# A decoder layer with a product-key expert FFN: weights behind their own dots, and the choice of experts in four parts

### What does this kernel compute?

```python
def peer_ffn(h, w_pq, sub_keys, u, v):
    q = (ht @ w_pq).reshape(T, PEER_HEADS, 2, PEER_DKEY // 2)
    s = jnp.einsum("thpd,hpnd->thpn", q, sub_keys, preferred_element_type=jnp.float32)
    s1, i1 = lax.top_k(s[:, :, 0], PEER_TOPK)          # 16 of 128 keys
    s2, i2 = lax.top_k(s[:, :, 1], PEER_TOPK)
    cand_s = (s1[..., :, None] + s2[..., None, :]).reshape(T, PEER_HEADS, PEER_TOPK * PEER_TOPK)
    cand_i = (i1[..., :, None] * PEER_NKEYS + i2[..., None, :]).reshape(...)
    top_s, pos = lax.top_k(cand_s, PEER_TOPK)          # 16 of 256 sums
    eidx = jnp.take_along_axis(cand_i, pos, axis=-1)
    g = jax.nn.softmax(top_s, axis=-1)
    ...
        a = jnp.einsum("td,thkd->thk", xc, u[ec])      # dots with the u rows
        w = (gcw * jax.nn.gelu(a.astype(jnp.float32))).astype(xc.dtype)
        return jnp.einsum("thk,thkd->td", w, v[ec])    # weighted sum of the v rows
...
    h = rms_norm(x, ffn_pre_gain[l]) * (1.0 + sc2) + sh2
    y = peer_ffn(h, peer_wq[l], peer_keys[l], peer_u[l], peer_v[l])
    x = x + g2 * rms_norm(y, ffn_post_gain[l])
```

### Which lines change?

`choose` is cut into functions for its rounds. The first two groups are chosen ahead of the first dots, one behind the other, with the four last adaLN slots between them as before. In the loop each batch's `weigh_batch` now follows its own dots, and a quarter of the choice of group g + 2 follows that: in the four batches of group g these are the first key round, the second key round with the sums, the first expert round, and the second expert round. The order on the other engines is unchanged.

```diff
--- before.py
+++ after.py
@@ -730,33 +730,35 @@
                 step(lambda vals, idx, here, src, left: dve.max_index(idx[:, part], vals[:, part], here), seen)
                 ch.settle()
 
-            def choose(g):
-
-                dve.wait_ge(s_ps, g + 1)
+            def key_round(g, r):
+
                 src = bank(SCORE_BANK[g])[:, 0:2 * NK]
-                for r in range(2):
-                    top8([(top_v[:, p, :], top_i[:, p, :], src[:, NK * p:NK * p + NK], work[:, p, :])
-                          for p in range(2)], r)
+                top8([(top_v[:, p, :], top_i[:, p, :], src[:, NK * p:NK * p + NK], work[:, p, :])
+                      for p in range(2)], r)
+
+            def add_scores():
+
                 dve.tensor_copy(top_f[:, :, :], top_i[:, :, :])
                 ch.link(dve.tensor_tensor(cand.rearrange("p (a b) -> p a b", a=K16),
                                           top_v[:, 0, :].unsqueeze(2).to_broadcast([P, K16, K16]),
                                           top_v[:, 1, :].unsqueeze(1).to_broadcast([P, K16, K16]), ALU.add))
-                for r in range(2):
-                    part = slice(8 * r, 8 * r + 8)
-                    top8([(best_v[:, g, :], best_p[:, :], cand, cand2)], r)
-                    if r == 0:
-                        dve.tensor_scalar(neg_best[:, g:g + 1], best_v[:, g, 0:1], -1.0, None, ALU.mult)
-
-                    dve.tensor_scalar(rank[:, 0, part], best_p[:, part], 4, None, ALU.logical_shift_right)
-                    ch.link(dve.tensor_scalar(rank[:, 1, part], best_p[:, part], 15, None, ALU.bitwise_and))
-                    ch.link(dve.tensor_tensor(hot, rank[:, :, part].unsqueeze(3).to_broadcast([P, 2, 8, K16]),
-                                              iota16[:, :].unsqueeze(1).unsqueeze(1).to_broadcast([P, 2, 8, K16]),
-                                              ALU.is_equal))
-                    ch.link(dve.tensor_tensor(hot, hot, top_f[:, :, :].unsqueeze(2).to_broadcast([P, 2, 8, K16]),
-                                              ALU.mult))
-                    ch.link(dve.tensor_reduce(sel[:, :, part], hot, AX.X, ALU.add))
-                    dve.scalar_tensor_tensor(out=row_idx[:, g, part], in0=sel[:, 0, part], scalar=float(NK),
-                                             in1=sel[:, 1, part], op0=ALU.mult, op1=ALU.add).then_inc(s_idx, 1)
+            def expert_round(g, r):
+
+                part = slice(8 * r, 8 * r + 8)
+                top8([(best_v[:, g, :], best_p[:, :], cand, cand2)], r)
+                if r == 0:
+                    dve.tensor_scalar(neg_best[:, g:g + 1], best_v[:, g, 0:1], -1.0, None, ALU.mult)
+
+                dve.tensor_scalar(rank[:, 0, part], best_p[:, part], 4, None, ALU.logical_shift_right)
+                ch.link(dve.tensor_scalar(rank[:, 1, part], best_p[:, part], 15, None, ALU.bitwise_and))
+                ch.link(dve.tensor_tensor(hot, rank[:, :, part].unsqueeze(3).to_broadcast([P, 2, 8, K16]),
+                                          iota16[:, :].unsqueeze(1).unsqueeze(1).to_broadcast([P, 2, 8, K16]),
+                                          ALU.is_equal))
+                ch.link(dve.tensor_tensor(hot, hot, top_f[:, :, :].unsqueeze(2).to_broadcast([P, 2, 8, K16]),
+                                          ALU.mult))
+                ch.link(dve.tensor_reduce(sel[:, :, part], hot, AX.X, ALU.add))
+                dve.scalar_tensor_tensor(out=row_idx[:, g, part], in0=sel[:, 0, part], scalar=float(NK),
+                                         in1=sel[:, 1, part], op0=ALU.mult, op1=ALU.add).then_inc(s_idx, 1)
 
             def split_last_rows():
 
@@ -792,25 +794,42 @@
                                   w_row[:, g, part].unsqueeze(2).to_broadcast([P, BATCH, OWN]), ALU.mult
                                   ).then_inc(s_wd, 1)
 
+            def choose(g):
+
+                dve.wait_ge(s_ps, g + 1)
+                key_round(g, 0)
+                key_round(g, 1)
+                add_scores()
+                expert_round(g, 0)
+                expert_round(g, 1)
+
             choose(0)
             for j in range(4):
                 ada_slot(GT2 + 2 * j)
             ch.link(add_bias(GT2))
             gate_of(GT2, PG2P).then_inc(s_mod, 1)
-            gates(0)
+            choose(1)
             for b in range(BATCHES):
-                if b * BATCH % K16 == 0:
-                    g = b * BATCH // K16
-                    if g + 1 < PG:
-                        choose(g + 1)
-                    if g + 1 == PG - 1:
-                        split_last_rows()
-                    if g:
-                        gates(g)
+                g, step = b * BATCH // K16, b % (K16 // BATCH)
+                if step == 0:
+                    gates(g)
                 dot_batch(b)
-                if b:
-                    weigh_batch(b - 1)
-            weigh_batch(BATCHES - 1)
+                weigh_batch(b)
+
+                later_g = g + 2
+                if later_g < PG:
+                    if step == 0:
+                        dve.wait_ge(s_ps, later_g + 1)
+                        key_round(later_g, 0)
+                    elif step == 1:
+                        key_round(later_g, 1)
+                        add_scores()
+                    elif step == 2:
+                        expert_round(later_g, 0)
+                    else:
+                        expert_round(later_g, 1)
+                        if later_g == PG - 1:
+                            split_last_rows()
 
 
             dve.wait_ge(s_rowev, 4)
```

### What does the profiler show before the change?

One profiled execution on the slowest core, in us unless ns is written; L12 is line 12 of the kernel. 1 busy time (PEld: TensorE's weight loads), 2 busy tenths in 40 slices (PEclk: granted clock), 3 DMA queues, 4 the chain that ended last, 5 costly groups with the idle time before them and its releaser, 6 DMA issues.

```text
span 381.1 us, 2735 instructions; the slowest of 8 cores (374.7 to 381.1 us)
## 1 busy us (share of the span) xinstructions
PE 234.9 (62%) x904; PEld 90.0 (24%) x904; DVE 222.1 (58%) x491; ACT 66.3 (17%) x128; POOL 82.4 (22%) x93
## 2 busy tenths in 40 slices
PE   1949599999999857894023550555245332563475
PEld 1424144433338324423000110111001110111121
DVE  0789768820566850597964479534597444344451
ACT  3690361242302121101100011000110000000011
POOL 3027400000000000066003311332132502331700
PEclk9979688888888875885557766775666968865688
DMA  7999989979999999999999999999999999999980
GB/s 187 353 349 341 338 277 273 344 247 301 334 343 337 340 340 344 339 348 304 341 345 332 337 345 336 319 290 341 331 348 340 320 342 341 347 335 346 316 292 29
DMA packets 17873, 121.08 MB, mean 318 GB/s; under 512 B 2114, under 2 KB 2370, under 8 KB 3908
## 3 DMA queue, kind: packets, MB, share of 16 engines
q0 software_dynamic: 9792, 67.11, 52.6%
q1 hardware_dynamic: 7776, 53.61, 42.6%
q10 hardware_dynamic: 292, 0.19, 0.2%
HBM read 120.64 MB, written 0.26 MB: 317 GB/s over the span
## 4 chain that ended last, share of the span: by engine, by line
PE 37%; DMA 36%; POOL 6%; DVE 6%; issue 5%; ACT 2%; DVEq 0%; POOLq 0%
DMA ring<-uv,row_idx 33%; PE psum L1069 10%; PE psum L898 5%; PE psum L904 5%; PE psum L842 5%; PE psum L832 4%; POOL ring L377 4%; DMA ring<-uv,half_idx 3%; POOL hT L358 3%; PE psum L1019 1%; PE psum L944 1%; PE psum L983 1%; DVE conv_u L791 1%; PE psum L1009 1%; DVE ring L601 1%
## 5 line engine op out<-in xcount | busy, mean ns | idle before, releaser
L1069 PE MATMUL psum<-ring,conv_u 128*64 128x512 f32 x256 | 86.5, 840 | 110.3 <-DVE conv_u L791 104.8
L779 DVE CUSTOM_DVE_ANT_0 ring<-ring,psum 128x1024 f32<-128x1024 f32 x64 | 77.1, 1220 | 76.2 <-DMA ring<-uv,row_idx 73.4
L377 POOL DMA_INDIRECT ring<-uv,row_idx x60 | 57.5, 959 | 243.4 <-DVE row_idx L758 119.7
L1069 PEld LDWEIGHTS psum<-ring,conv_u 128*64 128x64 f32 x256 | 23.7, 193 | 172.6 <-DVE conv_u L791 117.1
L567 DVE CUSTOM_DVE_ANT_0 ring<-ring,silu_c 128x1024 f32<-128x1024 f32 x44 | 53.7, 1271 | 2.9 <-DMA ring<-stream 2.9
L547 ACT ACTIVATE gelu<-dots 128x4 f32<-128x4 f32 x16 | 3.3, 205 | 153.7 <-DVE dots L779 153.7
L898 PE MATMUL psum<-hT,probs 128*128 128x512 f16 x64 | 20.1, 471 | 9.6 <-ACT probs L449 5.1
L1019 PE MATMUL psum<-ring,own 128*64 128x256 f32 (+1 forms) x96 | 18.7, 557 | 0.7 <-ACT own L520 0.7
L358 POOL TENSOR_TENSOR hT<-hT,rstd 128x512 f32<-128x512 f32 x8 | 13.8, 1754 | 24.0 <-PE psum L878 15.9
L832 PE MATMUL psum<-ring,h_own 128*66 128x512 f32 x32 | 17.4, 702 | 0.0
L904 PE MATMUL psum<-rows,hT 128*128 128x512 f16 x64 | 17.0, 415 | 0.0
(11 more groups left out here) (153 smaller groups left out, 262.5 us busy)
## 6 DMA issues: line engine op xcount, KB each, us to landing
ring<-stream SPq DMA_DIRECT2D x48, 1024.0 KB, 20.7
hT<-xT SPq DMA_DIRECT2D x4, 512.0 KB, 8.7
keys_sb<-keys SPq DMA_DIRECT2D x1, 1024.0 KB, 20.6
ring<-uv,row_idx POOLq DMA_INDIRECT x60, 13.0
ring<-uv,half_idx POOLq DMA_INDIRECT x8, 12.0
out<-tmp SPq DMA_DIRECT2D x1, 128.0 KB, 1.8
out<-tmp ACTq DMA_DIRECT2D x1, 128.0 KB, 1.8
par_sb<-par ACTq DMA_DIRECT2D x1, 48.5 KB, 6.8
```

The source lines that it names most:

```text
L377: pool.indirect_dma_start(out=block(n), out_offset=None, in_=uv, in_offset=bass.IndirectOffsetOnAxis(ap=row_idx[:, g, k:k + 1], axis=0)).t ...
L779: dve.tensor_tensor_reduce(out=w, in0=w, in1=bank(TWIN_BANK, 2), scale=1.0, scalar=0.0, op0=ALU.mult, op1=ALU.add, accum_out=dots[:, n // ...
L1069: ins = pe.matmul(bank(V_BANK)[OWN * a:OWN * a + OWN, :], w_diag[:, n // BATCH % 2, n % BATCH, :], w[:, BANK * a:BANK * a + BANK], start=( ...
```

### What were the times without the change?

| | us |
|---|---|
| time, median of 3 runs (lowest, highest) | 384.38 (382.74, 385.64) |
| the profiled execution: its own time | 382.89 |
| the profiled execution: span of its slowest core, which the trace shows | 381.1 |
| spans of the 8 cores | 374.7 to 381.1 |
| DVE busy | 222.1 (58%) |
| PE busy | 234.9 (62%) |
| DMA, mean over the span | 318 GB/s |
| DVE, dots (L779), idle before them for gathered blocks | 73.4 |

### Did it help?

Change in run time: -0.65%.

The changed kernel takes 381.88 us (median of 14 runs, 379.99 to 383.76) against 385.0 us of the kernel before (14 runs, 382.25 to 388.24): a ratio of 0.9935, with a 95% interval of 0.9909 to 0.9961. The ratio goes by the executions in the faster of the program's two states, so it isn't quite the quotient of the two medians. By the ratio the change is worth some 2.5 us (1.5 to 3.5), where 4.5 us were forecast. The profiled execution took 382.4 us; its slowest core is core 7 again, with a span of 380.6 us against 381.1.

A forecast was written before the change was run, and what follows sets the result against it. The prediction took the expert stage, from about 187 us on, as bound by the gathers. From 384.4 us it took 1.2 for the feed and 3.3 for the tail, giving 379.9 us, range 376.3 to 382.8.

The forecast's parts named there:

- gathers that are hardly broken: Expert stage from about 187 us: DMA share 0.96 to 1.00 in every stretch shown; worst after a choice 0.96 over 12 us.
- the term of the tail: Behind the last dots: 16 V matmuls left, 3.5 us, where 32 took 7.09 us; some 3.3 us saved.
- the way to a slower kernel: Last batch at PE's slow pace, gathers at 304 GB/s for four stretches: about 390 us; slower by over 1% given 0.05.
- The term of the feed: Expert-stage gathers: ring slots come free one batch of dots (some 12 us) earlier; a deeper DMA queue returns about 1.2 us.
- Spreading the choice of experts: On DVE: the unbroken choice of some 10 us for heads 2 and 3 becomes 2.5 us pieces that fit its waits.

### Why was the prediction wrong?

The main cause of the measured gain is the tail: the weights of the last batch but one come ahead of the last four dots, so that one batch of 16 V matmuls has to wait for these dots, not two. Moving only these weights in the kernel before gave 0.9912 and 0.9943 of its time in two sets of runs; the whole change gave 0.9935 and 0.9947; the whole change with only these weights put back gave 1.0016, though there a slow start of TensorE lengthened the tail as well.

- Right: that the kernel is bound by gathers that are hardly broken, and that the gain lies in the tail. The side taken, faster, was right too, and the time of 381.88 us lies inside the forecast range. The size was wrong: 4.5 us were forecast in two terms, 3.3 for the tail and 1.2 for the feed, and 2.5 us were measured (1.5 to 3.5). That is within 1%, to which the prediction gave 0.38, not the gain of over 1% that it held likelier (0.57).
- The step that failed is the term of the tail. It took 16 matmuls as half of the 7.09 us that 32 had taken at TensorE's quick pace, 3.5 us behind the last weights, with the transfers over by about 371. The tail, from the end of the last dots to the read of the sum, fell from 7.73 to 5.69 us on the mean of the cores: 2.0 us, not 3.3. Two things held it. The first is the transfers: the last four of the 16 matmuls need the last v half, and on seven of the eight cores the sum is now read 1.17 us behind its landing, whatever the matmuls ahead of it took. Four of these cores have a tail of 4.9 to 5.0 us, where 7.73 - 3.3 = 4.4 was forecast, and three one of 5.9 to 6.3. Before, the sum was read 2.97 us behind that landing on the mean of the cores, so 1.8 us, and not 3.3, stood behind the transfers and could go (that the tail fell by 2.0 is because the landing also came 0.6 us nearer to the last dots). The trace of the kernel before had this on the core that was read: the last v half landed at 372.5, not at 371, and the sum was read at 376.2.
- The second is the clock of the eighth core, the slowest. Its last batch took 6.48 us at a granted clock of 0.58, where before the tail ran at 1.00; its tail fell by 0.2 us only, and the slowest core sets the time. The prediction named that case as the way to a slower kernel: a lone last batch at the slow pace, 6.62 us, eating the whole gain of the tail (with gathers held at 304 GB/s, which didn't come: the same stretch ran at 344). It came true on single cores, and it should have been in the sum as a share of the cores. In two profiles of the changed kernel and one of the kernel with the weights early and the choice whole, the last batch ran at a clock of 0.71 or less on 1, 2 and 3 of the eight cores, and each time the slowest core was one of them: its batch took 6.48, 5.35 and 6.37 us and ended 3.7, 2.3 and 3.6 us behind the landing of the last v half, in place of 1.1. With only the weights of the last batch but one moved, none of 16 cores in two profiles ran so: there TensorE has no pause ahead of the last batch.
- The order of before had hidden this. There TensorE stood still for at most 3.0 us ahead of the tail's 32 matmuls, and ran them at 1.00 on all eight cores. With all of the change but the early weights of the last batch but one, it stood still for 11.4 to 15.8 us ahead of the same 32 matmuls, and these took 8.5 to 10.1 us. The Trainium skill, "TensorE: Matmul & The Clock Gate", section "Part 1: The HAM clock gate (the "warmup" mystery)", says that "the default state is throttled, and activity releases the throttle"; the trace agrees, with 32 matmuls in 7.09 us at a clock of 1.00 behind a pause of 2.55 us, and in 8.47 us, begun at 0.50, behind one of 13.4 us.
- The term of the feed, 1.2 us from a deeper DMA queue, was right as a rate in the middle of the stage and brought no time that can be seen. Slots that come free a batch earlier raised the gathers from 337.1 to 339.2 GB/s over 148 us (0.9 us), and then 0.4 us was given back in the 13 us up to 360, where the rate fell from 329.7 to 320.4. From the 14th MB of the gathers to their last byte the cores took 159.6 us on the mean before and 159.5 and 159.2 with the change, and 159.5 with the weights of that one batch moved alone. Beside the kernel with only that move, the whole change was no faster (0.9947 against 0.9943), within intervals that would hide half a microsecond and more. Why the rate falls there is open: in the first pair of profiles the gathered bytes still to come are the same to within 0.1 MB (5.86 and 5.76 MB after 350 us), but with the change all requests have been issued by then.
- Spreading the choice of experts brought nothing that can be seen: with the choice whole again and the weights early the kernel took 0.9905 of the time before, and the rate of the gathers stayed at 339.4 GB/s. With slots that come free earlier, a gather lies in the queue for 24.9 us before it lands (median), longer than a choice of 10 us holds VectorE.

### What carries over to other kernels?

Where transfers bound a stage, look for the work that stands behind the last of them: moving one batch of matmuls from behind the last dots to ahead of them gave all that a reordering of the whole loop gave. When half of the matmuls leave such a tail, don't price the rest at half the time. Ask first when the last transfer lands: what stands behind that landing is all that can be won by reordering (here 1.8 us of the 3.3 that were forecast). Then ask whether the engine will now stand still ahead of the rest and may start slow. Read the tail on all cores, since the slowest one decides.

### What did the runs show of the hardware that was not expected?

Two pauses of TensorE of the same length (3.47 and 3.48 us, two cores of one run, the same program) left different clocks behind them: 0.58 and 1.00. Ahead of the pause TensorE had run the batch before at 0.59 (359 to 366 us) on the one core and at 0.68 (360 to 366 us) on the other. In the second profile of the changed kernel a batch ran at 0.68 behind a pause of 2.08 us, and one at 1.00 behind 3.29 us. The length of the pause alone doesn't tell the pace of the batch behind it.

A deeper queue bought little: with the median time from issue to landing at 25.1 us in place of 13.0 on the slowest core, the gathers ran at 339.2 in place of 337.1 GB/s.

The scatter of the times comes in part from a stage that the change doesn't touch. From 60 to 120 us, in all eight profiles, a core has a granted clock either of 0.81 or of 0.97 to 1.00, and moves 307 to 320 or 330 to 337 GB/s to match. Neighbours in pairs go together: cores 0 and 1 of before ran high and the other six low, all eight ran low in the first profile of the changed kernel, only 0 and 1 in its second, only 6 and 7 in the kernel with all of the change but the early weights of the last batch but one. Two cores of the changed kernel's second profile (same columns as above), core 1, whose span was 377.4 us:

```profile
60.00:120.00 60.00, 60.00 (x219) 23.27 (x218) 33.10 (x64) 15.54 (x32) 0.00 (x0) 0.81 0.96 313
```

and core 6, whose span was 371.0 us:

```profile
60.00:120.00 60.00, 57.53 (x308) 25.55 (x308) 37.03 (x74) 17.61 (x37) 0.00 (x0) 1.00 1.00 336
```

TensorE is busy for all of the 60 us on the one, and the transfers, which wait for the slots that it frees, fall behind. 60 us at 23 GB/s less are 1.4 MB, some 4 us at 340 GB/s, more than the change is worth. That the clock is the cause of the lower rate was not tried by a run. A single profile can't tell changes of this size apart by the spans of its cores.
